# Last unit's rows added on the chip, and two pairs of experts among the four preloaded ones

## What was changed

The rows of the last unit are no longer scattered. A matrix of ones and zeros (`tmat`, token against row of the unit) is made on VectorE, and products of it with the scaled rows add them on TensorE to the shared rows. The read of all rows waits for the scatters of the other units only, and goes tile by tile into weight slots as they come free; `expert_rows` is set to zero early in the kernel, so that rows never scattered add nothing. The down product of the last unit but one is put ahead of the last unit's up product. The columns are split 512 to 512 between VectorE and TensorE. The order of units begins single, single, pair, single, pair, single, and goes on in rounds of triple, single, pair, where it was triple, pair, single; slots are given out by what comes free first, and the last unit is a triple where it was a pair. Helpers for a unit added in mid-stream are there, but `IN_PLACE` holds the last one alone.

```diff
+    def pair():
+        return kinds["P"].pop(0)
+    plan = [(0,), (1,), pair(), (2,), pair(), (3,)]
     while any(kinds.values()):
-        for kind in "TPS":
+        for kind in "TSP":
             if kinds[kind]:
                 plan.append(kinds[kind].pop(0))
-    out, at = [], 0
+    out, at = [], N_STATIC
     for ranks in plan:
-        out.append((ranks, tuple(range(at, at + len(ranks)))))
-        at += len(ranks)
+        if ranks[0] < N_STATIC:
+            out.append((ranks, ranks))
+        else:
+            out.append((ranks, tuple(range(at, at + len(ranks)))))
+            at += len(ranks)
...
-LOADS = [(n, r) for n, (ranks, _) in enumerate(UNITS) for r in ranks]
+LOADS = [unit for _, unit in sorted((j, (n, r)) for n, (ranks, at) in enumerate(UNITS) for r, j in zip(ranks, at))]
+CHOSEN = [n for n, (ranks, _) in enumerate(UNITS) if ranks[0] >= N_STATIC]
+LIST_OF = {m: i for i, m in enumerate(CHOSEN)}
+def places():
+    left = [None] + [j for _, at in UNITS for j in at]
+    slot, had, nth = list(range(N_STATIC)), [None] * N_STATIC, [0] * N_STATIC
+    for j in range(N_STATIC, E_N):
+        old = left[j - N_STATIC]
+        slot.append(NSLOT - 1 if old is None else slot[old])
+        had.append(old)
+        nth.append(0 if old is None else nth[old] + 1)
+    return slot, had, nth
+SLOT, HAD, NTH = places()
+IN_PLACE = (N_UNIT - 1,)
...
-        Gf = ar(27696, 2 * D).rearrange("p (s n) -> p s n", s=2)
-        yk = [ar(s, TOP_K * D) for s in (21552, 0, 6144)]
+        Gf = [xg[1], xg[2]]
+        yk = [ar(slot_at[SLOT[E_N - NSLOT + t]], TOP_K * D) for t in range(TT)]
+        tmat = ar(39600, 384).rearrange("p (t s) -> p t s", t=TT)
...
+        def rows_taken(eng, m):
+            if m < 2:
+                return
+            if m - 2 in IN_PLACE:
+                eng.wait_ge(sem("piece"), added(m - 2))
+            else:
+                eng.wait_ge(sem(f"d_sc{m % 2}"), 16 * len([u for u in range(m % 2, m, 2) if u not in IN_PLACE]))
...
+            sp.dma_start(yk_d.rearrange("(p r) n -> p (r n)", p=P), A["c_zero"].partition_broadcast(P)
+                         ).then_inc(sem("d_mb"), 16)
...
             def load_13(j, e):
-                k = j % NSLOT
-                if j >= NSLOT:
-                    sp.wait_ge(sem("gu_ps"), STEP_OF[LOADS[j - NSLOT][0]] + 1)
+                k = SLOT[j]
+                if HAD[j] is not None:
...
+                    sp.wait_ge(sem("gu_ps"), STEP_OF[LOADS[HAD[j]][0]] + 1)
                 sp.dma_start(slot13[k], A["w13"][e]).then_inc(sem(f"d_w13{k}"), 16)
...
-            sp.wait_ge(sem("dn_ps"), STEP_OF[LOADS[E_N - NSLOT][0]] + 1)
+            sp.wait_ge(sem("xt2"), N_UNIT - 2)
             for s in range(2):
-                sp.dma_start(Gf[:, s, :], mod_d[s, 5 * D:6 * D].partition_broadcast(P)).then_inc(sem("d_mb"), 16)
+                sp.dma_start(Gf[s], mod_d[s, 5 * D:6 * D].partition_broadcast(P)).then_inc(sem("d_mb"), 16)
...
-            sp.wait_ge(sem("dn_ps"), N_STEP)
-            sp.wait_ge(sem("scat"), 1)
+            for i in range(2):
+                sp.wait_ge(sem(f"d_sc{i}"), 16 * len([m for m in range(i, N_UNIT, 2) if m not in IN_PLACE]))
             for t in range(TT):
+                unit = LOADS[E_N - NSLOT + t][0]
+                sp.wait_ge(sem("gu_ps"), STEP_OF[unit] + 1)
                 src = yk_d[t * P * TOP_K:(t + 1) * P * TOP_K, :].rearrange("(p k) n -> p (k n)", k=TOP_K)
                 for hf in range(2):
+                    if hf:
+                        sp.wait_ge(sem("dn_ps"), STEP_OF[unit] + 1)
                     n = slice(hf * TOP_K * D // 2, (hf + 1) * TOP_K * D // 2)
                     sp.dma_start(yk[t][:, n], src[:, n]).then_inc(sem(f"d_big{2 * t + hf}"), 16)
...
             for n in range(1, N_UNIT):
                 if n + 3 < N_UNIT:
                     gather(n + 3)
-                scatter(n)
+                if n not in IN_PLACE:
+                    scatter(n)
...
+            def tokens_of(m):
+                dve.wait_ge(sem("slist"), 2 + LIST_OF[m] + 1)
+                if added(m) > 6:
+                    dve.wait_ge(sem("piece"), added(m) - 6)
+                for t in range(TT):
+                    ins = dve.tensor_scalar(tmat[:, t, :], iota1, lists[:, m, 3:4].bitcast(F32), -float(P * t),
+                                            ALU.subtract, ALU.is_equal)
+                ins.then_inc(sem("tmat"), 1)
+            def add_piece(m, i, half=False):
+                t, hf = (i, 0) if half else (i // 2, i % 2)
+                n = added(m) - 6 + i
+                dve.wait_ge(sem("piece"), n + 1)
+                y = ysh[:, t, 512 * hf:512 * hf + 512]
+                dve.tensor_tensor(y, y, ps[:, 7, :], ALU.add).then_inc(sem("added"), 1)
...
+                if n == N_STEP - 1:
+                    out_half(n - 1)
...
+            tokens_of(N_UNIT - 1)
+            for t in range(TT):
+                add_piece(N_UNIT - 1, t, half=True)
             total(0, range(TOP_K))
-            total(1, range(3))
-            dve.wait_ge(sem("d_mb"), 144 + 32)
+            total(1, range(TOP_K))
+            dve.wait_ge(sem("d_mb"), 160 + 32)
             final(0)
-            total(1, range(3, TOP_K))
             total(2, range(TOP_K))
             final(1)
             final(2)
...
+            def tokens_so_far():
+                for t in range(TT):
+                    mm(ps[:, t, :], ident, ysh[:, t, PV], True, False)
...
+                    down_step(n - 1)
+                    pe.wait_ge(sem("xtv"), N_UNIT)
+                    pe.wait_ge(sem("xta"), N_UNIT)
+                    tokens_so_far()
...
+            last, before = N_UNIT - 1, added(N_UNIT - 1) - 6
+            pe.wait_ge(sem("yv"), N_STEP)
             pe.wait_ge(sem("ya"), N_STEP)
+            pe.wait_ge(sem("tmat"), len(IN_PLACE))
             for t in range(TT):
-                mm(ps[:, t, 0:D - 640], ident, ysh[:, t, PV], True, False)
+                pe.wait_ge(sem("added"), before + t)
+                mm(ps[:, 7, :], tmat[:, t, :], yb[last % 2][:, DV]).then_inc(sem("piece"), 1)
+                mm(ps[:, t, :], tmat[:, t, :], yb[last % 2][:, PV], False, False)
+            for t in range(TT):
                 for k in range(TOP_K):
                     pe.wait_ge(sem(f"d_big{2 * t + 2 * k // TOP_K}"), 16 * (3 * KC // NRING + 1))
-                    ins = mm(ps[:, t, 0:D - 640], ident, yk[t][:, k * D + 640:(k + 1) * D], False, k == TOP_K - 1)
+                    ins = mm(ps[:, t, :], ident, yk[t][:, k * D + 512:(k + 1) * D], False, k == TOP_K - 1)
                 ins.then_inc(sem("rows_ps"), 1)
```

More of the change, by code:

```diff
@@ L85, in new_lists @@
     if n in (2, 3):
[L86 to L92, removed]
+        return CHOSEN[2 * (n - 2)], CHOSEN[2 * (n - 2) + 1]
+    return (CHOSEN[n],) if 3 < n < len(CHOSEN) else ()
+PARTS = (slice(0, 512), slice(512, D))
 DV, PV = PARTS
@@ L436, in lanes, with added @@
             return ap.unsqueeze(1).unsqueeze(1).to_broadcast([P, 2, 4, ap.shape[1]])
+        def added(m):
+            return 6 * len([u for u in IN_PLACE if u <= m])
+        def rows_taken(eng, m):
[5 more added lines that the diff above has]
+                eng.wait_ge(sem(f"d_sc{m % 2}"), 16 * len([u for u in range(m % 2, m, 2) if u not in IN_PLACE]))
         def unit_list(m):
-            return slist[:, m, :] if m < N_STATIC else lists[:, m, :]
+            return lists[:, m, :] if m in LIST_OF else slist[:, UNITS[m][0][0], :]
         win = A["w_in"].rearrange("(p c) n -> p c n", c=KC)
@@ L734, in _ @@
             for i in range(2):
-                pool.wait_ge(sem(f"d_sc{i}"), 16 * ((N_UNIT + 1 - i) // 2))
+                pool.wait_ge(sem(f"d_sc{i}"), 16 * len([m for m in range(i, N_UNIT, 2) if m not in IN_PLACE]))
             with pool.If(flag > 0):
                 pool.wait_ge(sem("d_list"), 16)
+                pool.wait_ge(sem("xt2"), N_UNIT)
                 pool.wait_ge(sem("dve_over"), 4 + 5 * TT + 1)
@@ L1662, in list_of @@
             def list_of(m, last):
-                dve.wait_ge(sem("made"), last - N_STATIC + 1)
+                dve.wait_ge(sem("made"), LIST_OF[last] + 1)
                 at = UNITS[m][1]
                 for i, (o, w) in enumerate(slots(at)):
-                    c = MADE + 12 * (m % 4) + 3 * i
+                    c = MADE + 12 * (LIST_OF[m] % 4) + 3 * i
                     dve.tensor_scalar(lists[o:o + w, m, 0:2], ps[o:o + w, 7, c:c + 2], NONE, None, ALU.add)
                     ins = dve.tensor_copy(lists[o:o + w, m, 2:3].bitcast(F32), ps[o:o + w, 7, c + 2:c + 3])
+                    if m in IN_PLACE:
+                        own(ins)
+                        ins = dve.tensor_scalar(lists[o:o + w, m, 3:4].bitcast(F32), ps[o:o + w, 7, c + 1:c + 2],
+                                                NONE + 1.0, None, ALU.add)
                 ins.then_inc(sem("slist"), 1)
+            def tokens_of(m):
[12 more added lines that the diff above has]
```

(20 more changed lines are left out.)

89 lines of the change are left out of this document (54 added, 35 removed).

## The computation

```python
def moe(h, p):
    x2 = h.reshape(-1, h.shape[-1])            # 384 x 1024
    ...
    gates = ...                                # 384 x 64, six of each row are not zero
    def expert(acc, e):
        wg, wu, wd, ge = e                     # 1024 x 256, 1024 x 256, 256 x 1024
        y = (jax.nn.silu(x2 @ wg) * (x2 @ wu)) @ wd
        return acc + ge[:, None] * y, None
    routed, _ = lax.scan(expert, jnp.zeros_like(x2), ...)
    shared = (jax.nn.silu(x2 @ p['shared_wg']) * (x2 @ p['shared_wu'])) @ p['shared_wd']
    return (routed + shared).reshape(h.shape)

def trunk_layer(x, mod, p, rope, past_k, past_v, s0):
    ...
    h = rmsnorm(x, p['g_pre_ffn']) * (1 + sc_f) + sh_f
    x = x + gt_f * rmsnorm(moe(h, p), p['g_post_ffn'])
```

## The kernel as it stood

| what | value |
|---|---|
| time, median of 3 (lowest to highest) | 1097.91 us (1097.43 to 1098.32) |
| profiled execution: its time, its span | 1094.95 us, 1093.2 us |
| PE busy (TensorE products) | 906.1 us (83%) |
| DVE / ACT / POOL busy | 362.9 / 219.3 / 140.7 us |
| moved by DMA | 291.24 MB, mean 266 GB/s |
| chain that ended last | PE 57%, DMA 31%, DVE 8% |
| on that chain: waits for expert weights (arena<-in_w) | 26% |
| on that chain: reading the expert rows (arena<-expert_rows) | 2% |

### Profiler output for the unedited kernel

How to read it: one execution, slowest core, us unless ns; L and a number is a source line. 1 busy time by engine, 2 the same in 40 slices (tenths; PEclk the granted TensorE clock), 3 DMA queues, 4 the chain that set the end, 5 groups by cost and what they waited for, 6 DMA issues and landing times.

```text
span 1093.2 us, 17860 instructions
## 1 busy us (share of the span) xinstructions
PE 906.1 (83%) x7242; PEld 486.5 (45%) x7242; DVE 362.9 (33%) x899; ACT 219.3 (20%) x457; POOL 140.7 (13%) x144
## 2 busy tenths in 40 slices
PE   4799998979997999999998969696968677785755
PEld 1464454548886864555543424242423233331222
DVE  1105486766354653443221212121111121100117
ACT  2212544323241412401111101011111010100102
POOL 0001004411070100001111101010111010100000
PEclk9898999999899999989998989898989897887978
DMA  9982550000404026364789999999999999999946
GB/s 371 392 314 79 192 194 6 0 1 4 123 13 147 13 78 289 133 266 162 269 340 423 425 418 420 399 410 404 400 383 423 379 420 382 405 396 381 363 178 261
DMA packets 47925, 291.24 MB, mean 266 GB/s; under 512 B 11457, under 2 KB 13633, under 8 KB 27217
## 3 DMA queue, kind: packets, MB, share of 16 engines
q1 hardware_dynamic: 38048, 270.75, 61.7%
q0 software_dynamic: 9792, 19.32, 4.7%
HBM read 284.89 MB, written 21.27 MB: 280 GB/s over the span
## 4 chain that ended last, share of the span: by engine, by line
PE 57%; DMA 31%; DVE 8%; issue 2%; ACT 1%; SPq 1%; DVEq 0%; POOLq 0%; ACTq 0%
PE ps L1750 52%; DMA arena<-in_w 26%; PE ps L1753 5%; DMA arena<-expert_rows 2%; DMA arena<-in_w_in 2%; DMA arena<-in_w_ada 1%; DVE arena L1198 1%; DVE arena L1427 1%; DVE arena L447 1%; DVE arena L1464 0%; DVE arena L1486 0%; DVE arena L1288 0%; DVE arena L1416 0%; DVE early L1271 0%; DMA expert_rows<-arena 0%
## 5 line engine op out<-in xcount | busy, mean ns | idle before, releaser
L1750 PE MATMUL ps<-arena 64*64 64x32 f32 (+9 forms) x5906 | 708.7, 389 | 135.6 <-DMA arena<-in_w 108.2
L1750 PEld LDWEIGHTS ps<-arena 64*64 64x64 f32 (+4 forms) x5906 | 343.4, 150 | 439.8 <-issue 373.2
L1530 DVE TENSOR_TENSOR arena<-arena,ps 128x256 f32<-128x256 f32 x36 | 15.2, 421 | 344.0 <-ACT arena L1051 343.9
L1051 ACT ACTIVATE arena<-ps 128x256 f32<-128x256 f32 x36 | 13.8, 383 | 357.9 <-PE ps L1750 357.9
L1753 PEld LDWEIGHTS ps<-const,arena 128*128 128x128 f32 x486 | 61.4, 171 | 46.8 <-issue 40.2
L1753 PE MATMUL ps<-const,arena 128*128 128x128 f32 x486 | 78.3, 292 | 2.4 <-DVE arena L1171 0.9
L711 POOL DMA_INDIRECT expert_rows<-arena x17 | 17.6, 1034 | 244.4 <-DVE arena L1669 203.9
L711 POOL DMA_INDIRECT expert_rows<-modrow,arena x16 | 16.6, 1035 | 238.0 <-DVE arena L1669 177.4
L1198 DVE SCALAR_TENSOR_TENSOR arena<-ps,col,arena 128x127 f32<-128x127 f32 (+1 forms) x60 | 24.9, 415 | 65.5 <-ACT arena L820 63.5
L1750 PE MATMUL ps<-arena,const 128*128 128x384 f32 (+4 forms) x144 | 31.8, 353 | 15.3 <-DMA arena<-expert_rows 14.4
L1750 PE MATMUL ps<-arena,small 128*32 128x512 f32 x192 | 28.9, 695 | 14.6 <-DMA arena<-in_w_ada 14.6
(11 more groups left out here) (232 smaller groups left out, 632.1 us busy)
## 6 DMA issues: line engine op xcount, KB each, us to landing
arena<-in_w SPq DMA_DIRECT2D x64, 2048.0 KB, 21.7
arena<-in_wd SPq DMA_DIRECT2D x64, 1024.0 KB, 22.0
arena<-in_w_ada SPq DMA_DIRECT2D x24, 1024.0 KB, 6.7
arena<-expert_rows SPq DMA_DIRECT2D x6, 1536.0 KB, 15.0
arena<-in_w_in SPq DMA_DIRECT2D x3, 2048.0 KB, 20.6
arena<-in_w_out SPq DMA_DIRECT2D x8, 512.0 KB, 5.5
arena<-mod_scratch SPq DMA_DIRECT2D x8, 512.0 KB, 8.7
arena<-in_w_in SPq DMA_DIRECT2D x1, 3072.0 KB, 23.0
```

The source lines that it names most:

```text
L1051: act.activation(sgl[n % 2], ps[:, 2 + n % 2, 0:FF], ACT.Silu).then_inc(sem("sg"), 1)
L1530: dve.tensor_tensor(hid[n % 2], sgl[n % 2], ps[:, 2 + n % 2, FF:2 * FF], ALU.mult).then_inc(sem("hid"), 1)
L1750: return pe.matmul(out, lhsT, rhs, start=start, stop=stop, skip_group_check=True)
```

## On the chip

The edit saved 1.2% of the run time.

The changed kernel took 1083.89 us (median of 4, 1081.58 to 1084.04), the kernel before 1097.67 us (median of 4, 1097.19 to 1098.32): a ratio of 0.9875, 95% interval 0.9855 to 0.9895. That is 13.8 us; 17.5 us were forecast. The profiled execution of the changed kernel took 1084.04 us, its span is 1082.2 us.

A forecast was written before the change was run, and what follows sets the result against it. The prediction took the kernel to be bound by weight slots at the experts' start and a serial 60 us after the last gate and up weights. Gains of 14 + 3.5 = 17.5 us gave 1080.4 us, range 1073 to 1087.

The forecast's parts named there:

- the start gains 3.5 us: At the start of the routed experts, early pairs free two slots at once, so transfers end earlier: 3.5 us net.
- 6 us of idle transfer time in 25 us: At the start of the routed experts, some 6 us of transfer time lie idle in the 25 us before it saturates.
- the tail gains 14 us: After the last gate and up weights land, the serial stretch to the end takes +46 us instead of +60.
- TensorE then becomes the later one: In the tail, reads end at about +32 us, while TensorE's row products end at +38.6 us.
- the down product put ahead takes one product out of the last unit's way: In the tail, with one down projection out of TensorE's way, the last unit's rows are there at about +15 us.
- order and tail are two terms of a sum: For the whole kernel, the tail's 14 us and the start's 3.5 us add to 17.5 us.
- the zeroing is free: Early in the kernel, zeroing 9.4 MB falls where the queues have room; no time was added for it.
- the way to slower: At the two early pairs, late token lists and second weights stall TensorE 12 us each: 1108 us; slower overall 0.03.

## Review

### Why the prediction was right, and where its terms were not

The forecast was 1080.4 us, 17.5 us down, with a range of 1073 to 1087; measured were 1083.89 us, 13.8 us down. The direction and the range held; the size of the tail's gain did not.

The main cause of the gain: the read of all expert rows, 9.4 MB, is issued at 1041.2 us of the profile instead of 1055.0 and runs beside the last unit's work, since it no longer waits for the last unit's rows, their scatter and its landing. Counted from the moment at which the last gate and up weights have landed, that is 12.6 us earlier, and the tail from there to the end is 9.8 us shorter. (That the reads are 13.8 us earlier on the time axis of the profile, and the time 13.8 us lower, is chance.) With the last unit still scattered and all else as in the changed kernel the time was 1090.56 us, a ratio of 0.9950 to the kernel before, where the changed kernel has 0.9875.

With the down product of the last unit but one put ahead, as here, the addition on the chip earns that only where that unit's down weights are queued before the last gate and up weights: the reads wait for that unit's scatter, and the last up product stands behind that down product. In the new order, whose last unit holds three experts, they are; in the old one they are not, and with the same tail and the old order the kernel took 1094.09 us, 0.9991: nothing that can be measured.

- That the start gains 3.5 us, from idle transfer time that pairs fill, less small gaps that come back. The net is right: from the first routed up product to the landing of the last gate and up weights it took 528.9 us instead of 532.5, 3.6 us less, and the DMA share between 540 and 560 us rose from 0.77 to 1.01. How it comes about was not forecast in size, so that the number fits so well is partly luck. With the new rounds but four singles first the same distance was 536.1 us, so in the profiles the early pairs gave some 7 us and the new rounds took some 4 of them back. The forecast's 6 us of idle transfer time in 25 us do not stand in the rows that it names, either: these give 10.4 us in 40.
- That the tail gains 14 us. This is the term that was too large: from that landing to the end it took 50.4 us instead of 60.2, 9.8 us less. The forecast for the 50.4 was 15 (the last scaled rows) + 6 (the adding products) + 17.6 (the row products) + 7 (norm, scaling and store), about 46. Measured: the last scaled rows 16.3 us after the landing; the token matrix and the six adding products 8.8 us; the row products 15.6 us; norm, scaling and store 9.7 us. The 8.8 instead of 6 have two causes: the matrix is made only after the scaled rows (0.76 us of issue, then 0.68 us of work), and for 3 us of the adding products TensorE's granted clock was 0.50, its lower level, which cost some 1.5 us. That each next one waits until VectorE has emptied the one bank (the piece of memory that it is written to) counts for less: at a clock of 1.00 the six took 5.76 us with one bank and 5.31 with three.
- That TensorE then becomes the later one. It held against the reads: they were issued 9.4 us after the landing instead of 7, the last of them landed at +35 us instead of +32, and no row product waited for them. It failed against VectorE, which the sum left out. From the last adding product on, at +24.5 us, VectorE works for 23.5 us (18 additions of rows, the scalings and the last sums) with 0.24 us of idle time, while TensorE is done 7.2 us before VectorE. With TensorE's row products ended 2.3 us earlier, by running those of the first 128 tokens ahead of the adding ones, the last instruction of VectorE moved by 0.66 us and the time not at all (1084.12 us). So the 15.6 us of row products are not a step of the path, and the 9.7 us behind them are mostly VectorE's remaining work.
- That the down product put ahead takes one product out of the last unit's way. This step was wrong as it was put. What it does depends on where its weights stand in the queue. In the old order they came behind the last gate and up weights, the last up product began 13 us after its own weights had landed, behind that down product, and putting the down product back behind shortened the tail from 59.2 to 53.5 us (1089.99 us, 0.9936). In the new order putting it back lengthened the tail from 50.4 to 55.6 us (1088.76 us, 0.9926), as the scatter and the reads came 8 us later. Leaving order and products alone and only issuing that down weight earlier shortened the tail of the old order from 59.2 to 48.1 us (1087.94 us, 0.9919). That settles the cause: with the queue full, the product waited for the place of its weight in the queue.
- That order and tail are two terms of a sum. They are not, as these runs show: the new order without the addition on the chip gives 0.5%, the addition without the order nothing, both together 1.25%. What the order gave the tail has nothing to do with early pairs: with four singles first and one triple kept back to be last, the tail was 49.4 us and the time 1085.40 us (0.9895).
- That the zeroing is free. Right: a second write of the same size left 1082.86 us, 0.9869.
- That the early pairs might stall TensorE by 12 us each (the way to slower). It did not happen: TensorE was busy for all of the 80 us from 520 to 600, in which both pairs lie.

What stays open is the price of the new rounds (triple, single, pair) in time. With the early pairs and the old rounds the kernel took 1079.40 us, 0.9847; the interval overlaps that of the changed kernel. The profiles point to a loss: between 600 and 980 us the rate is 400 or 401 GB/s with the new rounds and 402 to 405 with the old ones, which the DMA share, 0.98 in all, does not resolve. The fastest kernel that was run had the old rounds, earlier down weights and the first row products ahead of the adding ones: 1078.14 us, 0.9836.

### What to carry to other kernels

Where weights come through one full queue, write down for each product at the end of the program where its weight stands in that queue before moving the product: the same reordering was worth 5.2 us in one order of loads and cost 5.7 us in another. Two edits that touch the same last stretch should not be forecast as a sum, and a run of each one alone shows at once whether they need each other. Before waiting is taken from an engine at the end of a program, add up what each other engine still has to do from there: here VectorE had 23.5 us of work almost without a gap, and of the 2.3 us by which TensorE ended earlier 0.7 us reached VectorE's last instruction. And where a share stands near 1 over hundreds of microseconds, compare rates: a hundredth of the share was 3.8 us here.

### What was not expected of the hardware

Scatters issued while weight loads were in flight landed later. With the transfers otherwise idle a scatter landed 3.1 to 3.2 us after its issue (the last unit's in the kernel before, and that of the last unit but one in the two kernels where the weights had landed first: the old order with the new tail, and the new order with the down product behind). The last three of the changed kernel, issued while weights were still on their way, took 11.6, 10.0 and 7.6 us, and the one that gates the reads in the fastest kernel 9.3 us. The Trainium skill, DMA: Bandwidth & Descriptors, section Issuing engines are not separate DMA queues, says that transfers started by different engines end up on the same 16 DMA engines and interleave; these waits agree with that.

A full queue is not the whole reason, however. In the changed kernel the DMA share fell to 0.32 between 1035 and 1040 us, and to 0.06 to 0.16 from 1037 on, while the reads waited for that scatter until 1041.2: by these shares (an estimate) one to three of the 16 DMA engines were busy, and transfer time was idle just before 9.4 MB had to be read. What the scatter waited for in these 4 us is not shown.

The stretch from 470 to 500 us ran at a granted clock of 0.89 in the profile before and 0.83 in that of the changed kernel, and the first routed up product began 2.4 us later. In other runs of either order it began between 499.7 and 503.1 us. A difference of 2 us between two single profiles is therefore no finding by itself.
